# Unread TensorE products at seven places of the even mixer of a decoder trunk

## What was changed

A helper, `pe_turn`, takes the next PSUM bank and writes n products of the constant `ones_rms` with itself, 512 columns each, into it; no engine reads them. It is called at seven places of TensorE's program with n = 20, 16, 16, 16, 28, 8 and 12. The wait for the constant moves to the program's start. `T.turns` counts the calls, so that each has a key of its own for its bank.

```diff
--- before.py
+++ after.py
@@ -78,6 +78,7 @@
     def start(self):
         self.n = dict.fromkeys(SEMS, 0)
         self.turn = 0
+        self.turns = 0
         self.held = set()
         self.last = [None] * 8
 
@@ -704,12 +705,14 @@
 
         def pe_prog(p):
             e = p.e
+            p.wait_ge("p_const", "rms")
+            pe_turn(p, 20)
             p.wait_ge("p_const", "ident")
             pe_x(p, 0, range(4))
             p.wait_ge("d_r1", C_W30)
             b = p.bank("prm")
             e.transpose(out=pb[b][:, 0:128], in_=R1, identity=ident_f[:]).then_inc(*T.tick("m_prm", "prm"))
-            p.wait_ge("p_const", "rms")
+            pe_turn(p, 16)
             pe_rms(p, "mix0", 0)
             p.wait_ge("d_xsmp", 0)
             b = p.bank(("x", S))
@@ -744,18 +749,21 @@
                 if t == 1:
                     pe_in_sample(p)
                     pe_kv(p, 3)
+            pe_turn(p, 28)
             pe_rms(p, "x0", 0)
             pe_out(p, "m0", Wout_e, yTe, 2)
             pe_hist(p, 0)
             pe_pool(p, 3)
             pe_conv(p, 3)
             pe_hist(p, 1)
+            pe_turn(p, 8)
             pe_rms(p, "x0", 1)
             pe_tok(p, "sa", lambda c: aS[1][:, c, :], NS, ("v_za", S))
             pe_ln(p, "a", S)
             pe_tok(p, "sb", lambda c: aS[0][:, c, :], NS, ("a_zb", S))
             pe_tok(p, "pa", lambda c: zaP[:, c, :], 30, ("v_zh", 3))
             pe_tok(p, "pb", lambda c: zb[:, c, 512:527], 15, ("a_zb", (3, 3)))
+            pe_turn(p, 12)
             pe_pool_sample(p)
             p.wait_ge("d_wq", 0)
             pe_q(p, 0, 0, 0, 3)
@@ -793,6 +801,13 @@
             pe_tok(p, "pd", lambda c: gd[:, c, 512:514], 2, ("v_gd", (3, 3)))
             pe_attn(p, 1, lambda part: pe_out(p, "m1", Wout_o, yTo, 3, part))
             pe_ffn(p, 1)
+
+        def pe_turn(p, n):
+
+            T.turns += 1
+            b = p.bank(("turn", T.turns))
+            for i in range(n):
+                p.e.matmul(pb[b][:, :].rearrange("p (a b) -> p a b", b=128), lhsT=ones_rms[:], rhs=ones_rms[:].unsqueeze(1).to_broadcast([128, 4, 128]), start=True, stop=True)
 
         def pe_x(p, t, blocks):
             e = p.e
```

## The program it belongs to

```python
h = _rmsnorm(x, W['norm_mix'][layer])
p = h @ W['w_in_even'][i]
za = p[..., :D_A] * jax.nn.sigmoid(p[..., D_A:2 * D_A])
zb = p[..., 2 * D_A:]
ca, ha = _causal_dwconv(za, hist_a[i], W['conv_a_w'][i], W['conv_a_b'][i])
ya = jax.nn.silu(_layernorm(ca, W['ln_a_g'][i], W['ln_a_b'][i]))
yb, hb = _multiscale_pool(zb, hist_b[i], pos0, W['pool_b_w'][i], W['pool_b_scale'][i])
x = x + jnp.concatenate([ya, yb], axis=-1) @ W['w_out_even'][i]
...
h = _rmsnorm(x, W['norm_x'][layer])
x = x + _cross_attn(h, mem_k[layer], mem_v[layer], W['wq_x'][layer], W['wo_x'][layer])
h = _rmsnorm(x, W['norm_ffn'][layer])
x = x + _swiglu(h, W['w_gate'][layer], W['w_up'][layer], W['w_down'][layer])
```

## Where the time went without the edit

| what | value |
|---|---|
| time, 3 runs | 2029.74 us median (2028.14 to 2151.36) |
| profiled execution, time / span of slowest core | 2030.43 / 2028.8 us |
| spans of the eight cores | 2014.6 to 2028.8 us |
| TensorE busy | 1880.6 us, 93% |
| VectorE / ScalarE busy | 865.0 / 644.8 us |
| chain that ended last | PE 84%, ACT 5%, DVE 4%, DMA 3%, issue 3% |
| mean granted TensorE clock, cores | 0.959 to 0.962 |
| granted clock 20 to 40 us / 40 to 60 us | 0.66 / 1.00 |
| granted clock 60 to 80 us / 80 to 100 us | 0.67 / 0.98 |
| granted clock 244 to 248 us / 252 to 256 us | 0.50 / 1.00 |
| TensorE's waits up to 400 us for ScalarE's squares (L1441) | 21.7 us in 4 waits |

### Its profile

One profiled execution on the slowest core, in us unless ns is written; L12 is line 12 of the kernel. 1 busy time (PEld: TensorE's weight loads), 2 busy tenths in 40 slices (PEclk: granted clock), 3 DMA queues, 4 the chain that ended last, 5 costly groups with the idle time before them and its releaser, 6 DMA issues.

```text
span 2028.8 us, 31206 instructions; the slowest of 8 cores (2014.6 to 2028.8 us)
## 1 busy us (share of the span) xinstructions
PE 1880.6 (93%) x11792; PEld 920.2 (45%) x11792; DVE 865.0 (43%) x1499; ACT 644.8 (32%) x1170; POOL 128.1 (6%) x187
## 2 busy tenths in 40 slices
PE   5799878898999999999989999999899999999996
PEld 2344344454344454544444444455443444444444
DVE  2454534454424133142256766554542513224136
ACT  2565644565421210101121222356542110110115
POOL 2000000001101010000100000000111000000000
PEclk8899878999999999999998999999999999999999
DMA  9754332634557282342142000533555623023004
GB/s 178 154 127 96 77 75 33 104 64 73 84 93 98 45 120 36 58 71 32 13 84 31 1 2 17 94 53 63 84 83 94 94 43 63 1 32 63 1 1 168
DMA packets 114334, 136.92 MB, mean 67 GB/s; under 512 B 8261, under 2 KB 78125, under 8 KB 114157
## 3 DMA queue, kind: packets, MB, share of 16 engines
q0 software_dynamic: 90640, 99.76, 32.7%
q1 hardware_dynamic: 21597, 32.96, 5.9%
q10 hardware_dynamic: 1952, 2.21, 0.4%
HBM read 212.66 MB, written 14.58 MB: 112 GB/s over the span
## 4 chain that ended last, share of the span: by engine, by line
PE 84%; ACT 5%; DVE 4%; DMA 3%; issue 3%; SPq 1%; POOL 0%; DVEq 0%; ACTq 0%; POOLq 0%
PE pb L702 68%; PE pb L1194 7%; PE pb L1219 3%; DMA slots<-w_up 2%; ACT hA L1441 2%; PE pb L1133 2%; DVE hA L1890 1%; SPq L486 1%; DMA W<-ck 1%; PE pb L935 1%; PE pb L1032 1%; PE pb L806 1%; PE pb L1153 0%; DMA hA<-x_p 0%; PE pb L1123 0%
## 5 line engine op out<-in xcount | busy, mean ns | idle before, releaser
L702 PE MATMUL pb<-hA,slots 128*128 128x512 bf16 x3904 | 876.4, 384 | 18.7 <-DVE hA L1890 6.7
L702 PEld LDWEIGHTS pb<-hA,slots 128*128 128x128 bf16 x3904 | 380.5, 99 | 480.6 <-issue 49.2
L2173 DVE TENSOR_TENSOR W<-W,pb 128x512 bf16<-128x512 f32 x168 | 115.5, 688 | 493.1 <-PE pb L702 379.9
L1703 ACT ACTIVATE W<-pb 128x512 f32<-128x512 f32 x168 | 100.3, 597 | 694.3 <-PE pb L702 585.1
L702 PE MATMUL pb<-W,slots 128*128 128x512 bf16 x1120 | 244.9, 379 | 4.2 <-DVE W L2249 3.4
L2194 DVE TENSOR_TENSOR xT<-xT,pb 128x512 f32<-128x512 f32 x256 | 172.2, 686 | 111.8 <-PE pb L702 75.1
L1890 DVE SCALAR_TENSOR_TENSOR hA<-xT,prm,W 128x512 bf16<-128x512 f32 x192 | 131.6, 745 | 89.5 <-ACT W L1462 89.5
L702 PEld LDWEIGHTS pb<-W,slots 128*128 128x128 bf16 x1120 | 108.6, 98 | 134.8 <-issue 6.1
L1194 PE MATMUL pb<-hA,slots 128*128 128x512 bf16 x576 | 143.8, 376 | 0.0
L1905 DVE TENSOR_TENSOR xT<-xT,pb 128x512 f32<-128x512 f32 x128 | 84.7, 684 | 78.8 <-PE pb L702 78.7
L702 PE MATMUL pb<-slots 128*128 128x512 bf16 x512 | 115.4, 385 | 0.0
(11 more groups left out here) (289 smaller groups left out, 1660.2 us busy)
## 6 DMA issues: line engine op xcount, KB each, us to landing
W<-ck POOLq DMA_DIRECT2D x32, 512.0 KB, 5.3
W<-cv POOLq DMA_DIRECT2D x32, 512.0 KB, 6.5
slots<-w_gate POOLq DMA_DIRECT2D x12, 768.0 KB, 10.2
slots<-w_up POOLq DMA_DIRECT2D x12, 768.0 KB, 13.7
slots<-w_down POOLq DMA_DIRECT2D x6, 1536.0 KB, 21.1
W<-W SPq DMA_DIRECT2D x96, 67.5 KB, 2.8
slots<-w_in_odd POOLq DMA_DIRECT2D x10, 512.0 KB, 9.3
slots<-wq_x POOLq DMA_DIRECT2D x8, 512.0 KB, 9.8
```

The costliest lines, as they stand in the source:

```text
L702: inst = p.e.matmul(out, lhsT=l, rhs=r, start=start and i == 0, stop=stop and i == n - 1)
L1703: p.e.activation(out=silu_buf(p), in_=bk(("g", l, f, t))[:, :], func=AF.Silu).then_inc(*T.tick("a_silu", (l, f, t), frees=("g", l, f, t)))
L2173: p.e.tensor_tensor(out=act[:, f - g_first(g), t, :], in0=silu_buf(p), in1=bk(("u", l, f, t))[:, :], op=ALU.mult).then_inc(*T.tick("v_act" ...
```

## Expected

TensorE, busy 93% of the span, was taken to bound the kernel. Gains of 6.5, 2.8 and 2.5 us less 2 to 3 of overrun made 9 to 10, 7 kept after longer waits: 2022.5 us, range 2015 to 2030.

## On the chip

About level: a run takes 0.35% less time than it did.

The kernel took 2021.38 us (median of 22 runs, 2016.80 us the lowest), against 2028.25 us before in the same comparison (22 runs). The ratio is 0.9965, 95% interval 0.9949 to 0.9981: 7.1 us faster (0.0035 of 2028.25), by the interval 3.9 to 10.3 us.

What follows compares the result with a forecast made beforehand.

Steps and rivals of the forecast that it cites:

- first in-projection: Even mixer, 96 products: 23.80 us would fall to 21.0 at 0.22 us each, a gain of 2.8 us.
- four sums of squares: Sums behind waits: 3.35 to 3.57 us each would fall to 1.89, gaining 1.5 to 1.7 each, 6.5 us in all.
- pooling, output and queries: Pooling behind 74.91, output behind 246.24, queries behind 299.35: some 2.5 us more gained.
- overrun: Ahead of the sum at 74.91 and sample pooling at 299.35: new products partly outlast the wait, costing 2 to 3 us.
- the 6.8 feared: Time of 16 new products at the lower level, about 0.43 us each, running over the wait by about 2 us.
- 5.09 less 3.5 us: Idle time of 5.09 us ahead of a sum, less 16 new products at the upper level taking 3.5 us.
- the deduction: From 9 to 10 us gained, 7 kept: part would become longer waits for loads, or for VectorE at the history sums.

## Afterwards

### Why the prediction was right

**The main cause.** TensorE keeps its upper clock level, 2.4 GHz, through waits in which it used to fall to 1.2 GHz, and the real products behind the waits run at full speed. The kernel went from 2028.25 to 2021.38 us (ratio 0.9965, 0.9949 to 0.9981), where 2022.5 us had been forecast. In the profiled execution, on the six cores whose clock was not held at 0.81, the first in-projection took 20.88 us, before 22.2 to 23.8; the sum of squares for tile 1 took 1.89 us in place of 3.57 wherever all its eight products were recorded; the first 24 query products took 5.34 us, before 6.7 to 8.3. TensorE, busy for 93% of the span, reached the attention at 315.46 us instead of 324.79. With one product at each place instead of 8 to 28 the kernel took 2028.49 us (ratio 1.0011), so neither the shift of the PSUM banks nor the earlier wait for the constant shows any gain (interval 0.9986 to 1.0036). The Trainium skill says in "TensorE: Matmul & The Clock Gate", Part 1, that the throttled state is the default and that activity releases it; the traces agree: with one product and 8.48 us of idle time ahead of it the same sum takes 3.57 us again.

**The sum over the stages was right in its total, and its terms partly offset each other.** Forecast were 6.5 us for four sums of squares, 2.8 for the first in-projection and 2.5 for pooling, output and queries, less 2 to 3 us of overrun (new products that run on past the end of the wait), so 9 to 10 us in the mixer (the terms add up to 8.8 to 9.8). Measured were 9.3 us up to the first scores of the attention. That the total came out so near is partly luck: the gains at the sums and the in-projection were put 2.2 us too high, and so was the overrun, by about as much.

- The four sums gave less. On the six cores the first sum took 1.67 to 1.89 us on three and 3.50 to 3.54 us on the other three, the one for tile 1 was at full speed on all, the one ahead of the attention on four. Taking 1.89 us for a sum at full speed, that is a mean gain of about 0.7, 1.7, 1.3 and 1.4 us, 5 us in all and not 6.5. The step that was off: that the clock stays up through the 2.65 to 2.75 us of wait that remain behind the new products at the first and the third of these sums. It does so on some cores and not on others.
- The in-projection gave about 2.1 us (23.0 on the mean of eight cores before, 20.88 after), not 2.8; it had been worked out from one core that needed 23.80.
- Pooling, output and queries gave about what was forecast. On the mean the output products took 14.1 us in place of 14.7 and the first queries 5.3 in place of 7.3. The pooling behind the sum for tile 1 took 0.7 us less, but the stage behind it then waited longer for VectorE, so that little of this counts.
- The overrun of 2 to 3 us hardly came. Where it was expected, ahead of the sum for tile 1 and of the sample pooling, 1.26 and 0.76 us of the wait were left on core 0. The products at those places ran in part at the lower level: 16 took 4.11 us, between the 3.6 of full speed and the 6.8 feared. On cores 1 and 6 they took 5.3 us ahead of the sum for tile 1, and nothing of the wait was left. The largest overrun is ahead of the first in-projection, where 16 took 5.30 us on five of the six cores, in place of a wait of 4.7 us, and the projection followed with no idle time. That is some 0.6 us by these figures, an estimate.
- The first place had no term. The forecast counted it among the handovers to ScalarE and VectorE, but there TensorE waits for the first load. Behind its 20 products the first 8 transposes took 1.04 to 1.06 us in place of 1.94, and the last transpose ended 1.6 us sooner (at 16.5 us, mean of the six cores, in place of 18.1). The first sum began only 0.3 us sooner. So the wait ahead of that sum had grown from 5.0 to 6.3 us, and the 16 products there left 2.7 us of it, not the 1.6 that 5.09 less 3.5 us had promised: a fill in one wait made the next one longer. Without the first four fills (the last three places alone) that wait was 4.7 to 5.2 us, as before.

The rows of core 1 after show the clock lost in such a wait, timeline and windows of TensorE (L703 is the sum and the projection, L810 the new products; in the windows, busy time, instructions, granted clock, DMA share, GB/s):

```profile
15.72 3.62 PE L810 MATMUL pb<-ones_rms 128*128 128x512 bf16 x16
22.08 3.50 PE L703 MATMUL pb<-hA,ones_rms 128*128 128x512 bf16 x8 [2.74 <-ACT hA L1456]
...
28.11 5.30 PE L810 MATMUL pb<-ones_rms 128*128 128x512 bf16 x16
33.24 20.88 PE L703 MATMUL pb<-hA,slots 128*128 128x512 bf16 x96
```

```profile
20.00:24.00 4.00, 1.92 (x5) 0.75 1.12 134
24.00:28.00 4.00, 2.27 (x16) 0.83 1.28 150
28.00:32.00 4.00, 4.00 (x19) 0.60 1.16 206
```

On core 0 the windows read:

```profile
20.00:24.00 4.00, 1.04 (x5) 1.00 1.26 146
24.00:28.00 4.00, 2.27 (x24) 1.00 1.24 145
28.00:32.00 4.00, 3.38 (x16) 1.00 1.12 206
```

And on core 2, timeline:

```profile
22.51 1.89 PE L703 MATMUL pb<-hA,ones_rms 128*128 128x512 bf16 x8 [2.75 <-ACT hA L1456]
...
27.09 5.30 PE L810 MATMUL pb<-ones_rms 128*128 128x512 bf16 x16
```

Core 1 falls to the lower level about a wait of 2.74 us, its sum takes 3.50 us, and its next 16 products take 5.30. Core 0 keeps 1.00 throughout, and its 16 take 3.61. Core 2 keeps 1.00 through 2.75 us and has its sum at full speed, but its clock falls right behind: it is 1.00 from 24 to 28 us and 0.57 from 28 to 32, with the next 16 products running since 27.09.

**Little was lost to later waits.** Part of the 9 to 10 us was expected to turn into longer waits for loads and for VectorE at the history sums, 2 to 3 us. The wait at the history sums is the same 2.18 us before and after, and with the last three places alone as well, so the work ahead of it had moved along. Waits for loads took a little: between the in-projection of tile 1 and the sum for tile 2 TensorE waits for them for 2.8 us instead of 2.5, and the stretch takes 50.9 us instead of 50.3 (means, with single cores from 48.8 to 52.4). The mean core, over many executions, kept 8.7 us up to the end. (The 2.1 us by which the part behind the first scores was shorter in the profiled execution are not a gain of the change: with one product at each place that part took 1695.2 us.) The slowest core, which the metric takes, gained 7.2 us. So the deduction had about the right size and the wrong place: it lies between the mean core and the slowest one, whose distance grew from 6.7 to 8.2 us. That the size fitted is luck. What makes the cores spread was not looked into.

**Both halves pay.** With the first four places alone the kernel came out at 0.9974 (0.9948 to 0.9999) of the time before, with the last three alone at 0.9987 (0.9978 to 0.9996). They brought the start of the attention forward by 4.2 and 4.9 us, all seven by 9.3.

### What to carry to other kernels

Where TensorE bounds the kernel and waits for a few microseconds in a chain of other engines, look at the stage behind the wait: if its products take twice what the same take elsewhere, the wait costs more than its own length, and products that nobody reads can win that back. Size the fill from the idle time in the trace so that it leaves as little of the wait as it can without running over: behind fills that left 2.65 to 2.75 us the clock still fell on some cores. Then read the trace again with the fills in: one fill can lengthen the next wait, as the first one here did, from 5.0 to 6.3 us. Look also for waits that got none. This one, core 0 after, was left as it was:

```profile
180.07 6.74 PE L703 MATMUL pb<-hA,slots 128*128 128x512 bf16 x23 [4.38 <-DVE aS L2035]
```

These 24 products took 6.7 to 8.3 us on most cores before and after, 5.3 at full speed. A fill there is worth 1.4 to 3 us by these figures, an estimate that no run tests. Count the gain only in the stages right behind the waits; here seven places and 116 products gave 7.1 of 2028 us, or 0.35%.

### What the runs showed of the hardware

- The same wait behind the same products keeps or loses the clock from core to core: with 2.75 us of it on core 2 the next 8 products took 1.89 us, with 2.74 us on core 1 they took 3.50.
- Products of 16 columns put in by the hundred (928 in place of the 116 wide ones) brought idle time of their own: gaps of 3.28 and 3.63 us on core 0 that no wait in the profile explains, and the first in-projection 2.7 us late. The 116 wide products had no such gap. What causes it was not looked into.
- In the profiled execution after, cores 4 and 5 held a granted clock of 0.81 from about 36 to 244 us but for a fall to 0.50 near 70 us, while cores 6 and 7 of the same die showed 1.00 where they ran dense products (160 to 164 and 200 to 204 us). The 72 products that take 15.70 us at full clock took 19.08 us on core 5. The Trainium skill ("TensorE: Matmul & The Clock Gate", Part 1) describes a limit of 13/16 of the clock that takes in a whole die once three of its cores run dense products; 13/16 is the 0.81 seen, but here it was two cores and not the die. Nothing here shows that the new products bring it about.
